# Splitting the first gate projection's second half around the queries' transposes, and moving the own root from GpSimd to VectorE

**Profile.** One profiled execution on the slowest core, in us unless ns is written; L12 is line 12 of the kernel. 1 busy time (PEld: TensorE's weight loads), 2 busy tenths in 40 slices (PEclk: granted clock), 3 DMA queues, 4 the chain that ended last, 5 costly groups with the idle time before them and its releaser, 6 DMA issues.

```text
span 483.1 us, 6942 instructions; the slowest of 8 cores (480.6 to 483.1 us)
## 1 busy us (share of the span) xinstructions
PE 466.9 (97%) x2603; PEld 382.9 (79%) x2603; DVE 321.7 (67%) x535; ACT 261.4 (54%) x489; POOL 45.6 (9%) x112
## 2 busy tenths in 40 slices
PE   7995999999999999999999999999999999989995
PEld 3984788888887888887788888888888887778885
DVE  3657978887567767897898873462643449486643
ACT  4686269975656456656655533542654436445451
POOL 5823000000200002100400000000000001400020
PEclk9998899999999999999999999999999999999999
DMA  7999255266941552342222136431054244339602
GB/s 185 304 334 284 86 179 179 88 215 197 312 149 45 166 204 109 123 176 96 65 66 75 57 105 220 159 105 65 8 210 155 107 175 155 107 98 320 218 18 87
DMA packets 17105, 72.58 MB, mean 150 GB/s; under 512 B 2160, under 2 KB 2416, under 8 KB 11952
## 3 DMA queue, kind: packets, MB, share of 16 engines
q1 hardware_dynamic: 17072, 72.13, 45.0%
HBM read 71.08 MB, written 1.05 MB: 149 GB/s over the span
## 4 chain that ended last, share of the span: by engine, by line
PE 66%; DVE 13%; ACT 7%; DMA 4%; issue 4%; POOL 3%; SPq 1%; DVEq 0%; ACTq 0%; POOLq 0%
PE bank L685 64%; DMA x_stat<-in_xn 4%; PE bank L793 2%; ACT junk L1058 2%; DVE la L1545 1%; DVE la L1552 1%; DVE w_lo L1296 1%; SPq L580 1%; DVE kd_f L1358 1%; ACT w_hi L1048 1%; ACT w_hi L1034 1%; DVE pre_t_lo L1373 1%; DVE total L1344 1%; DVE row_lo L1378 1%; DVE turn L1333 1%
## 5 line engine op out<-in xcount | busy, mean ns | idle before, releaser
L1296 DVE SCALAR_TENSOR_TENSOR w_lo<-w_raw,col_s,w_hi 128x512 fp32r<-128x512 f32 (+1 forms) x128 | 85.9, 735 | 39.5 <-ACT w_hi L1034 39.3
L685 PE MATMUL bank<-w_hi,own_hi 128*128 128x512 f32 (+1 forms) x240 | 94.1, 392 | 1.5 <-DVE w_lo L1296 1.5
L1034 ACT ACTIVATE w_hi<-w_raw,col_s 128x512 fp32r<-128x512 f32 (+1 forms) x128 | 80.1, 704 | 26.1 <-DMA w_raw<-in_w 26.1
L685 PE MATMUL bank<-w_lo,own_hi 128*128 128x512 f32 (+1 forms) x240 | 92.5, 385 | 0.0
L685 PE MATMUL bank<-w_hi,own_lo 128*128 128x512 f32 (+1 forms) x240 | 90.5, 386 | 0.0
L685 PEld LDWEIGHTS bank<-w_hi,own_hi 128*128 128x128 f32 x240 | 45.7, 190 | 11.8 <-DVE w_lo L1296 2.2
L685 PEld LDWEIGHTS bank<-w_lo,own_hi 128*128 128x128 f32 x240 | 45.5, 190 | 9.1
L685 PEld LDWEIGHTS bank<-w_hi,own_lo 128*128 128x128 f32 x240 | 45.5, 190 | 8.2
L685 PE MATMUL bank<-w_hi,pre_t_hi 128*128 128x512 f32 x112 | 44.6, 398 | 0.0
L685 PE MATMUL bank<-w_lo,pre_t_hi 128*128 128x512 f32 x112 | 43.8, 391 | 0.0
L685 PE MATMUL bank<-kd_hi,row_hi 128*128 128x512 f32 x112 | 43.7, 390 | 0.0
(11 more groups left out here) (221 smaller groups left out, 845.9 us busy)
## 6 DMA issues: line engine op xcount, KB each, us to landing
w_raw<-in_w SPq DMA_DIRECT2D x40, 1024.0 KB, 6.7
pre_stat<-in_xn SPq DMA_DIRECT2D x14, 512.0 KB, 8.4
pre_t_raw<-in_xt SPq DMA_DIRECT2D x14, 512.0 KB, 4.3
row_raw<-in_xn SPq DMA_DIRECT2D x28, 256.0 KB, 2.9
w_raw<-in_w SPq DMA_DIRECT2D x2, 512.0 KB, 7.4
own_raw<-in_xt SPq DMA_DIRECT2D x2, 512.0 KB, 9.9
x_stat<-in_xn SPq DMA_DIRECT2D x2, 512.0 KB, 22.1
x_end<-in_xn SPq DMA_DIRECT2D x2, 512.0 KB, 8.3
```

The lines of the kernel that those rows point to most:

```text
L685: return nc.tensor.matmul(dst, weights, moving, start=start, stop=stop)
L1034: ins = A(piece(w_hi, n, k), piece(w_raw, n, k), ACT.Copy, scale=g)
L1296: ins = STT(piece(w_lo, n, k), piece(w_raw, n, k), g, as_f32(piece(w_hi, n, k)), ALU.mult, ALU.subtract)
```

**Old kernel.**

| what | value |
|---|---|
| time before, median of 3 | 484.7 us (484.62 to 485.03) |
| profiled execution: time, and span of its slowest core | 484.86 us, 483.1 us |
| TensorE (PE) busy | 466.9 us, 97% of the span |
| VectorE (DVE) busy | 321.7 us, 67% |
| ScalarE (ACT) busy | 261.4 us, 54% |
| GpSimd (POOL) busy | 45.6 us, 9% |
| chain that ended last, by engine | PE 66%, DVE 13%, ACT 7%, DMA 4%, POOL 3% |

**Computes.**

```python
h = rmsnorm(x, g_pre)                      # x * rsqrt(mean(x*x) + eps) * g_pre
(q_a, k_a, v_a, lr_a, z_a, q_b, k_b, v_b, z_b, m_a, m_b) = split_cols(h @ w_in)
...
qb, kb = rope(q_b, positions), rope(k_b, positions)   # x1*cos - x2*sin, x2*cos + x1*sin
s = einsum(qb, kb) * HD ** -0.5                       # window of two chunks of 64
p = softmax([s, sink])[:-1]
o_b = (p @ v_b) * silu(z_b)
y_b = o_b @ w_branch_swa
...
out = (gate_a * y_a + gate_b * y_b) @ w_out
x = x + rmsnorm(out, g_post)
```

**Patch.** The second half of the first gate projection is done in two passes: both tiles by `w_hi`, then the queries' transposes, then both tiles by `w_lo`. VectorE makes that half's `w_lo` just ahead of its copies of the queries' transposes, no longer ahead of the second block of queries. Both halves of that block of weights are released piece by piece (`NPIECED` 7, was 5). VectorE, not GpSimd, makes the own root (a shift for a first value and three Newton steps) and the rotary factors times it; the halo's two half sums are added ahead of the root. ScalarE, not VectorE, scales the own values, ahead of splitting the two halves. GpSimd's later roots take one Newton step, not two.

```diff
--- before.py
+++ after.py
@@ -124,13 +124,15 @@
 plan("out", 0, banks=(P0, P1))
 plan("out", 1, banks=(M0, M1, K0))
 
-INSIDE = {("zB", 0): [("QT", 0), ("QT", 1)], ("zB", 1): [("PT", 0)],
+INSIDE = {("zB", 0): [("QT", 0), ("QT", 1)],
+          ("zB", 1): [("PT", 0)],
           ("mB", 0): [("PV", 1), ("SC", 3), ("PT", 2)], ("mB", 1): [("PV", 3)],
           ("yB", 0): [("OT", 1)],
           ("yB", 1): [("lr", YB_STEP), ("K", YB_STEP), ("sf", YB_STEP - 1), ("lg", YB_STEP)],
           ("qA", 0): [("sf", NSTEP - 1)],
           ("mA", 0): [("GO", 0), ("UP", 2), ("UP", 3)], ("mA", 1): [("OA", 0), ("OA", 1)],
           ("yA", 1): [("YT", 0)], ("out", 0): [("YT", 1)]}
+LOW_WEIGHTS_LAST = ("zB", 0)
 HELD = [job for jobs in INSIDE.values() for job in jobs]
 
 
@@ -138,7 +140,7 @@
 VECTOR_ORDER.insert([job for job, _ in VECTOR_ORDER].index(("UP", 3)) + 1, (("GO", 0), (M0, M1)))
 
 
-INSIDE_AFTER = {("yB", 0): 1, ("out", 0): 1, ("zB", 0): NT + 1, ("qA", 0): NT + 1}
+INSIDE_AFTER = {("yB", 0): 1, ("out", 0): 1, ("qA", 0): NT + 1}
 
 
 FILL = {}
@@ -163,7 +165,7 @@
 NRING = 4
 NWARM = 25
 
-NPIECED = 5
+NPIECED = 7
 
 
 KEPT = HALF_OF["kA"]
@@ -197,12 +199,12 @@
 
 HI_BEFORE = {_n: _a for _a, _b in zip(WEIGHTED, WEIGHTED[1:]) for _n in chunk_halves(_b)}
 LO_BEFORE = dict(HI_BEFORE)
-START, IN_KV, IN_ZB = "start", "in kv", "in zB"
+START, IN_KV, IN_QB, IN_ZB = "start", "in kv", "in qB", "in zB"
 for _job, _hi, _lo in (
         (("qB", 0), (None, None), (START, None)),
         (("qB", 1), (("kv",), None), (("kv",), IN_KV)),
-        (("zB", 0), (None, None), (("qB", 0), None)),
-        (("zB", 1), (("KT",), IN_ZB), (("KT",), ("PT", 0))),
+        (("zB", 0), (None, None), (("qB", 0), ("QT", 0))),
+        (("zB", 1), (("KT",), IN_ZB), (("zB", 0), ("PT", 0))),
         (("mB", 0), (("SC", 1), ("SC", 2)), (("zB", 1), ("PV", 1))),
         (("mB", 1), (("SC", 3), ("SC", 3)), (("PT", 2), ("OT", 0))),
         (("yB", 1), (("lg", 0), ("K", 2)), (("K", 1), ("K", 2))),
@@ -214,6 +216,8 @@
         (("out", 0), (("YT", 0), None), (("YT", 0), ("YT", 1)))):
     for _n, _h, _l in zip(chunk_halves(_job), _hi, _lo):
         HI_BEFORE[_n], LO_BEFORE[_n] = _h or HI_BEFORE[_n], _l or LO_BEFORE[_n]
+HI_BEFORE[chunk_halves(("zB", 0))[0]] = IN_QB
+HI_BEFORE[chunk_halves(("zB", 0))[1]] = IN_QB
 
 
 
@@ -465,7 +469,7 @@
 
         exp_ok, total_ok = sem("exp_ok"), sem("total_ok")
         warm_ok, warm_read = sem("warm_ok"), sem("warm_read")
-        third_sum_ok, trig_ok, orh_ok = sem("third_sum_ok"), sem("trig_ok"), sem("orh_ok")
+        third_sum_ok, own_v_ok, orh_ok = sem("third_sum_ok"), sem("own_v_ok"), sem("orh_ok")
         osq_ok, y_ok, esq_ok, first_mean_ok, rms_ok, norm_ok, end_ok = (
             sem(n) for n in ("osq_ok", "y_ok", "esq_ok", "first_mean_ok", "rms_ok", "norm_ok", "end_ok"))
 
@@ -702,6 +706,8 @@
                 if job == PLAN[-1][0]:
                     order = [(half, t) for t in range(NT - 1) for half in range(2)]
                 for step, (half, t) in enumerate(order):
+                    if job == LOW_WEIGHTS_LAST and half:
+                        break
                     n = chunk_halves(job)[half]
                     r = SLOT[n]
                     if step == INSIDE_AFTER.get(job, NT):
@@ -725,8 +731,30 @@
                         ins = start_of_state(job, state_banks, half, r)
                     if half == 0 and t == NT - 1:
                         ins.then_inc(w_used, 1)
+                if job == LOW_WEIGHTS_LAST:
+                    second_half(job, toks)
                 if job == PLAN[-1][0]:
                     last_tile(job, toks[NT - 1])
+
+            def second_half(job, toks):
+
+                n = chunk_halves(job)[1]
+                r, banks = SLOT[n], BANKS[job]
+                for t in range(NT):
+                    for k in range(KH):
+                        if t == 0:
+                            pe.wait_ge(first_hi_ok, pieces_before(n) + k + 1)
+                        for part in toks[t]:
+                            mm(bank[banks[t]][:, :], part[:, KH + k, :], w_hi[r][:, k, :], False, False)
+                for held in INSIDE[job]:
+                    run(held)
+                for t in range(NT):
+                    for k in range(KH):
+                        if t == 0:
+                            pe.wait_ge(first_lo_ok, pieces_before(n) + k + 1)
+                        ins = mm(bank[banks[t]][:, :], toks[t][0][:, KH + k, :], w_lo[r][:, k, :],
+                                 False, k == KH - 1)
+                    ins.then_inc(full[banks[t]], 1)
 
             def last_tile(job, toks):
 
@@ -1105,8 +1133,16 @@
                     functions(WITH_EXP_TANH)
                 elif job == ("qB", 1):
 
-                    for b in BANKS["kv",]:
-                        wait_taken(act, ("kv",), b)
+                    act.wait_ge(rs_ok, 1)
+                    act.wait_ge(halo_sum_ok, 2)
+                    for t, (b, c) in enumerate(((P0, 2 * P), (P1, 0))):
+                        wait_full(act, ("kv",), b)
+                        A(kvn[:, 1 + t, P:2 * P], bank[b][:, c + P:c + 2 * P], ACT.Copy, scale=rs[:, 1 + t:2 + t]) \
+                            .then_inc(own_v_ok, 1)
+                    for n in [n for n in HI_BEFORE if HI_BEFORE[n] == IN_QB]:
+                        split_half(n)
+                    act.wait_ge(halo_sum_ok, 3)
+                    act.wait_ge(own_v_ok, NT)
                     for k, (n, t, toks) in enumerate(WINDOWS):
                         act.wait_ge(win_v_ok, k)
                         A(vw[toks, n, :], kvn[toks, t, P:2 * P], ACT.Copy).then_inc(win_v_ok, 1)
@@ -1385,6 +1421,29 @@
                 raw, hi, lo = (flat(x[:, k, :]) for x in own[t])
                 TT(lo, raw, as_f32(hi), ALU.subtract).then_inc(own_lo_ok, 1)
 
+            def own_rates():
+
+                mean, t, r = nw[0][:, 0:NT + 1], nw[1][:, 0:NT + 1], rs[:, 0:NT + 1]
+                dve.wait_ge(sq_ok, NT + 1)
+                link(TS(mean, ssum[:, 0:NT + 1], 1.0 / D, EPS, ALU.mult, ALU.add))
+                link(TS(t.bitcast(i32), mean.bitcast(i32), 1, None, ALU.arith_shift_right))
+                link(TS(r.bitcast(i32), t.bitcast(i32), -1, 0x5F3759DF, ALU.mult, ALU.add))
+                for _ in range(NEWTON):
+                    link(STT(t, r, -0.5, mean, ALU.mult, ALU.mult))
+                    link(TT(t, t, r, ALU.mult))
+                    link(STT(r, t, 1.5, r, ALU.add, ALU.mult))
+                TS(half_rs[:, 0:NT + 1], r, 0.5, None, ALU.mult).then_inc(rs_ok, 1)
+
+            def scaled_angles():
+
+                dve.wait_ge(sin_ok, 2)
+                for t in range(NT + 1):
+                    r = rs[:, t:t + 1]
+                    TS(cos_r[:, t, :], cos_t[:, t, :], r, None, ALU.mult)
+                    TS(sin_r[:, t, 1, :], sin_t[:, t, :], r, None, ALU.mult)
+                    ins = TS(sin_r[:, t, 0, :], sin_t[:, t, :], r, -1.0, ALU.mult, ALU.mult)
+                link(ins)
+
             V.memset(junk[:, :], 0.0).then_inc(warm_ok, 1)
             V.memset(total[:, :], 0.0).then_inc(total_ok, 1)
             V.memset(ssum[:, 0:1], 0.0).then_inc(no_sum_ok, 1)
@@ -1401,20 +1460,25 @@
                 for n in [n for n in LO_BEFORE if LO_BEFORE[n] == job]:
                     split_half(n)
                 if kind == "kv":
+                    wait_full(dve, job, P0)
+                    halo_kv = turn[1][CH:P, 0:2 * P]
+                    V.tensor_copy(halo_kv, bank[P0][0:CH, 0:2 * P]).then_inc(halo_sum_ok, 1)
+                    dve.wait_ge(halo_sum_ok, 1)
+                    TT(halo_kv, halo_kv, bank[P0][CH:P, 0:2 * P], ALU.add).then_inc(halo_sum_ok, 1)
+                    own_rates()
+                    dve.wait_ge(rs_ok, 1)
                     for n in [n for n in LO_BEFORE if LO_BEFORE[n] == IN_KV]:
                         split_half(n)
-                    dve.wait_ge(trig_ok, 1)
+                    scaled_angles()
+                    dve.wait_ge(halo_sum_ok, 2)
+                    TS(kvn[CH:P, 0, P:2 * P], halo_kv[:, P:2 * P], rs[CH:P, 0:1], None, ALU.mult) \
+                        .then_inc(halo_sum_ok, 1)
                     for t, (b, c) in enumerate(((P0, 0), (P0, 2 * P), (P1, 0))):
                         wait_full(dve, job, b)
-                        toks, kv = slice(0, P), bank[b][:, c:c + 2 * P]
-                        if t == 0:
-                            toks, kv = slice(CH, P), turn[1][CH:P, 0:2 * P]
-                            V.tensor_copy(kv, bank[b][0:CH, 0:2 * P]).then_inc(halo_sum_ok, 1)
-                            dve.wait_ge(halo_sum_ok, 1)
-                            TT(kv, kv, bank[b][CH:P, 0:2 * P], ALU.add).then_inc(halo_sum_ok, 1)
-                            dve.wait_ge(halo_sum_ok, 2)
-                        rotate(kv[:, 0:P], t, 2, turn[0][toks, t * P:(t + 1) * P], kvn[toks, t, 0:P], toks)
```

(29 more changed lines are left out.)

**Effect.** The kernel now needs 1.2% less time.

The changed kernel takes 478.96 us (median, 478.56 to 479.20) against 484.66: ratio 0.9881, 95% interval 0.9864 to 0.9898, so 5.7 us or 1.2% faster. Executions in which the cores of one die ran tens of microseconds longer than the others are left out of every comparison here. In the profiled executions the slowest core's span went from 483.1 to 477.1 us, the median core's from 481.8 to 475.7.

What follows compares the result with a forecast made beforehand. TensorE bounds nearly the whole kernel, but VectorE holds it up where the change acts. Scores 6.5 us earlier, about 1 us lost again, about 5.6 us remaining: 479.2 us, range 477.2 to 481.8.

Steps and rivals of the forecast that it cites:

- one sentence on the clock: Around the gate projection's start: with so short a gap the clock should stay up, giving back about 2 us more.
- The root: Own root on VectorE: 13 small dependent operations of about 0.2 us, about 2.6 us in all, ending at 35.1 us.
- the keys' gain of 3.2 us: Rotated queries come 3.2 us sooner from the earlier keys; the keys' transposes start about 3.4 us earlier.
- The gate projection starts early: With pieces released one by one, TensorE starts the gate projection near 43.0 us instead of 48.19.
- queries 3.2 + 2.7 us sooner: Rotated queries near 52.8 us instead of 58.75: 3.2 us from the earlier keys, 2.7 from the moved split.
- scores 6.5 sooner: After the queries' transposes, the scores should start 6.5 us earlier.
- What is given back: Behind the scores VectorE splits ahead of the gate's product; TensorE loses about 1 us before the first probabilities' transposes.
- the later stages only keep the gain: After the first probabilities' transposes, later stages follow TensorE and should keep the remaining gain of about 5.6 us.

**Why the prediction was right, and what it missed.**

The forecast was 479.2 us, 5.5 us below 484.7; measured were 478.96. The early part of its sum holds within a few tenths; one term at the far end was missing, and one sentence on the clock promised something that was not there to win. Gains, and times of a stage or of the end, are medians of the eight cores of a profiled execution, counted from the end of the own squares (ScalarE's last sum of squares of the core's own tokens); where a core is named, times count from the start of its span.

**The main cause: VectorE's queue, not TensorE's idle time as such.** Before the change each later stage waited for what VectorE had reached: keys rotated, then low weights, then queries rotated. The change takes work off that queue ahead of the rotated queries, which are ready at 20.76 us and not 26.32, 5.56 us sooner. Undoing the parts one at a time shows what each is worth at the end of the span, where the changed kernel has 444.28 us and the kernel before 450.55: the gate projection's order 3.8 us, root and factors on VectorE 1.2, values on ScalarE with the early halo sum 1.1, one Newton step less in the late roots 1.0, release by pieces 0.9. The order's 3.8 us is more than VectorE's queue: on the two cores that kept their clock without it, it was 2.0 to 2.2, and the other six, whose clock fell, lost 1.3 to 2.4 us more. Given to the kernel before alone, with its release by pieces, the order brought 2.5 us, for 482.0 us against 484.3; with 1.2, 1.1 and 1.0 for the other three parts that is 5.8 of the 6.3 us. ScalarE's new place for splitting the gate's weights was not undone by itself; on core 5 it ended that work 10.35 us behind the own squares before and 10.48 after, so it brought nothing there.

**The root.** Forecast: 13 dependent operations of 0.2 us, 2.6 us. Measured: 31.23 to 33.78 us, 2.55. That size was right. What it buys was told too simply. The prediction saw GpSimd occupied from 32.60 to 40.61 us and put the keys' gain of 3.2 us down to this chain; of the 2.90 us measured at the keys, the root and the factors account for 1.48 (found by putting them back on GpSimd) and the values and the halo sum for 1.42 (found by putting those back). Most of GpSimd's 8 us never held VectorE up. Ahead of splitting the queries' last weights VectorE waited for ScalarE's high part and not for the root, here in the kernel before:

```profile
34.93 2.74 DVE L1296 SCALAR_TENSOR_TENSOR w_lo<-w_raw,col_s,w_hi 128x512 fp32r<-128x512 f32 x4 [5.18 <-ACT w_hi L1034]
```

That split began 2.5 us behind the own squares on every core before, and 2.6 with the root on VectorE: the root fits into a wait that VectorE has anyway. Only behind the split did VectorE wait for GpSimd, 2.94 us, and in place of that wait it now makes the factors in 1.45 (36.47 to 37.92 us). It goes on 6.72 us behind the own squares and not 8.20, which is the 1.48 us.

**GpSimd beside VectorE.** With the root back on GpSimd its small operations took 0.19 us, and 0.52 to 0.62 from the moment at which VectorE began to split weights, an operation that reads two tensors of SBUF. The same two figures stand in the trace of the kernel before. The Trainium skill (SBUF — State Buffer, Who interferes with whom) states that a VectorE instruction with two SBUF inputs contends with a GpSimd instruction that reads SBUF, one of them being held up whole. The durations here agree with it; no run here tells this cause from another. On core 5 of the kernel before, four such operations took 2.55 us from start to start, where four undisturbed ones take 1.1; by that estimate the slowing made up about half of VectorE's wait of 2.94 us.

**The gate projection starts early.** Forecast: near 43.0 us instead of 48.19, 5.2 us sooner. On core 5 it started at 42.50, but the own squares of that core had also ended 1.2 us earlier than in the trace of the kernel before. Counted from them it came 4.7 us sooner (15.77 to 11.05): right in mechanism, half a microsecond over, as TensorE ends the queries' projection near 42.0 us in both kernels and now starts the gate projection right behind it and the keys' transposes.

**The clock.** The prediction said that a clock that stays up gives back about 2 us more. It did stay up (1.00 from 50 to 52 us on core 5, 0.50 before), but there was nothing to give back, since the lower clock had cost the kernel before nothing. In its trace cores 3 and 6 kept the full clock where the six others fell to half. Core 6, stretch 50 to 52 us and its transposes:

```profile
50.00:52.00 2.00, 2.00 (x11) 1.65 (x10) 1.97 (x4) 0.21 (x1) 0.00 (x0) 1.00 0.00 0
```

```profile
44.28 0.63 PE L793 MATMUL bank<-mat_raw,kw 128*128 128x128 f32 x4 [1.43 <-DVE kw L1423]
...
57.45 1.97 PE L793 MATMUL bank<-mat_raw,q_rope 128*128 128x128 f32 x16 [0.97 <-DVE q_rope L1436]
```

From the keys' to the queries' transposes it took 13.17 us; core 5, at half clock until 52 us, took 58.80 - 45.63 = 13.17 too. The faster core only waited longer for VectorE, 0.97 us and not 0.34, and it ended 450.8 us behind its own squares, no sooner than the median's 450.55. The sum of the forecast followed VectorE and did not add the 2 us, so the total was not hurt, but as a statement of where time goes the sentence was wrong. At the new pace the clock does count, so that keeping it up is a condition of the gain though not a term of its own. With the gate projection in the old order TensorE waits 2.9 us and then has a dense stretch to itself, and the cores that fell took 6.3 us for it where the others took 4.65. With the gate projection's halves released whole, the clock fell on two cores; their queries' transposes started 2.9 us behind the rotated queries where five others were 1.3 behind, and they ended 1.5 us later than those.

**The queries and the scores.** Forecast: queries 3.2 + 2.7 us sooner, scores 6.5 sooner. Measured: 2.90 + 2.66 us, and 6.2. Right in mechanism, a few tenths over.

**What is given back.** Forecast: about 1 us between scores and first probabilities' transposes, as VectorE has the next split ahead of the gate's product. Measured: that stretch went from 8.1 to 9.1 us; on core 5 TensorE waited 0.59 us for `sb`, behind the split at 55.74, and 0.23 for the probabilities. Right. That left 5.23 us gained there, against a forecast of 5.6.

**The missing term.** The prediction had the later stages only keep the gain, and passed over the last lines of the diff, one Newton step less in GpSimd's later roots. At 425 us of core 5 TensorE had waited 1.64 us for branch A's output, which hangs on such a root, 1.11 us shorter now; the wait fell to 0.24. With the step put back the wait was 1.49 us again and the end 0.99 us later. So the changed kernel's median core gained 6.1 to 6.3 us and not 5.6.

**Why the total came out so close.** The metric is the slowest core. In the profiled execution that was core 7, where TensorE waited 2.73 us for its first weights and finished the queries' projection at 44.9 us, not 42.0, as its clock stood at 0.50 from 13 to 16 us behind that wait; its span was 1.4 us longer than the median core's. In the kernel before core 3 had such a late start too (3.12 us, and 0.50 from 12 to 15 us), and its end, 450.54 us behind its own squares, was that of the median core, because VectorE was later still. A part of the gain is thus lost on cores that now show their late start: 5.7 us in the metric out of 6.3 in the chain. That the measured time lies 0.2 us from the forecast is partly luck, an unseen gain of 1.0 against tenths lost elsewhere.

**What to carry to other kernels.**

Follow the queue of the engine that the big engine waits for, and cost each operation on it ahead of the awaited result; moving a split behind the rotations (2.7 us) was worth as much as taking the root's tail, values and halo sum off it together (2.9 us). Half clock costs only where TensorE itself sets the pace, so check with a core that kept its clock before counting it as a gain, and check again at the pace that the change sets. Before moving a slow chain, look for what else the waiting engine waits for: of 8 us on GpSimd only 2.94 held VectorE up. When the work starts at different times on different cores, count from the event that starts the chain: effects of 1 us that whole times hid then repeat within tenths on eight cores, and read the whole diff, since a small change far from its theme can sit on a wait of its own.

**What the runs showed of the hardware.**

- The fall of the clock is not settled by the length of the wait. In the old order of the gate projection cores 2 and 3 both waited 2.9 us (2.90 and 2.91); core 2 went on at 1.00, core 3 ran 56 to 58 us at 0.50. With the new order alone, three cores of eight fell, one of them behind a wait of 2.10 us, while a core that waited 3.25 kept 1.00. With the halves released whole, three cores waited 1.93 us ahead of the gate projection, and two of them fell. The Trainium skill (TensorE: Matmul & The Clock Gate, What's actually happening) calls the warm-up run-variable, depending on the phase of the clock gate at the start of a kernel; no run here tests that. What the rows here show is a fall that differs from core to core in one execution.
- GpSimd's power operation on 128x3 numbers took 0.88 us, and 1.01 to 1.04 on 128x4 late in the kernel, where its multiplications took 0.20. VectorE's whole root from a shift and three Newton steps took 2.55 us.
- Independent operations of VectorE on 128x32 elements started every 0.15 us though each lasted 0.24; dependent ones on 128x3, each waiting for a semaphore of the one before, started every 0.20 and lasted 0.16.
